# Phase 1 of a two-phase encoder block: gate branch one step behind attention, and a new order of weight loads

## The edit

The gate branch (vs, u, z_gmlp, statistics, spatial product) of step q runs in step s = q + 1, beside the attention work of step s, so the loop has a seventeenth pass with the gate branch alone. h then lives for two steps and gets a third buffer (in the spare weight slot, later in tmm). The buffers b and d swap their roles from step to step (X and Y). The w_in blocks are loaded as v, q, k, vs, u, z instead of vs, u, v, z, q, k. w_ada is loaded whole into eight places in four weight slots, its product is made by column groups on 32 partitions each, and the bias is added after the transposition. The mask of the scan is made on the chip, the rank-16 weights come in one load and are cast by ScalarE, and the pair mask is 128 wide. At the change of phase the slots get other weights (m_gla in the q/k slot, m_gmlp in v's, w_br_gla in vs's, w_br_gmlp in u's, w_out in z's), and their loads are placed as the products end.

```diff
-        wa = [flat(w).bitcast(F32)[:, k * 2 * D:(k + 1) * 2 * D] for w in (Wst, Wqk) for k in range(2)]
+        wa = [flat(w).bitcast(F32)[:, k * 2 * D:(k + 1) * 2 * D] for w in (Wst, Wzm, Wu, Wvs) for k in range(2)]
...
+        def hbuf(s):
+
+            if s % 3 < 2:
+                return hT[s % 3][:]
+            src = flat(Wst)[:, 4 * D:6 * D] if s < NST - 2 else tmm[0][:].bitcast(BF16)
+            return src.rearrange("p (k t) -> p k t", t=ST)
...
         def sp_setup(e):
             e.dma_start(out=scT[:], in_=cT[:, :, :]).then_inc(ld_sc, 16)
+            for k in range(2):
+                e.dma_start(out=xt[k], in_=xrows(st1(0)[1], k)).then_inc(x_ld[k], 16)
             for kc in range(8):
-                if kc >= 4:
-                    e.wait_ge(wa_mm, kc - 3)
-                e.dma_start(out=wa[kc % 4], in_=w_ada[kc * 128:(kc + 1) * 128, 0:2 * D]).then_inc(wa_ld[kc % 4], 16)
-                if kc == 3:
-                    for k in range(2):
-                        e.dma_start(out=xt[k], in_=xrows(st1(0)[1], k)).then_inc(x_ld[k], 16)
-                    e.dma_start(out=bada2, in_=b_ada[0:1, 0:2 * D].broadcast_to([2, 2 * D])).then_inc(ld_c, 16)
+                e.dma_start(out=wa[kc], in_=w_ada[kc * 128:(kc + 1) * 128, 0:2 * D]).then_inc(wa_ld[kc], 16)
+                if kc == 2:
+                    e.dma_start(out=bT[:], in_=bT_d[:, :]).then_inc(ld_c, 16)
                     e.dma_start(out=ngT[:], in_=ngT_d[:, :]).then_inc(ld_c, 16)
-                    e.dma_start(out=i2[:], in_=i2_d[:, :]).then_inc(ld_c, 16)
+                    e.dma_start(out=sel8[:], in_=sel8_d[:, :]).then_inc(ld_c, 16)
+                    e.dma_start(out=wra32, in_=wra_d[:, :, :]).then_inc(ld_wra, 16)
                     for dn in range(2):
                         e.dma_start(out=A4[dn], in_=A4_d[dn][:, :]).then_inc(ld_a4, 16)
                     e.dma_start(out=lorow[:], in_=lo_d[:, :]).then_inc(ld_a4, 16)
+
+        def sp_late(e):
...
                 if s == NST - 1:
-                    e.wait_ge(p_zm, 2 * NST)
-                    w_load(Wzm, W_BG, W_BG)
+                    load_h(e, 0)
                     load_v(e, 0)
                     load_sb(e, 0)
-                if s < NST:
-                    g = st1(s)[1]
-                    e.wait_ge(a_v, 2 * s + 2)
-                    e.dma_start(out=vsc[g], in_=flat(vb[s % 2])).then_inc(st_v[s % 2], 16)
-                if s == NST - 1:
-                    e.wait_ge(p_v, 2 * NST)
-                    w_load(Wv, W_BM, W_BM)
                 if s == NST - 1:
                     e.wait_ge(p_k, NST)
-                    w_load(Wqk, W_O, W_O)
+                    w_load(e, Wqk, W_ML)
+                    e.wait_ge(p_v, 2 * NST)
+                    w_load(e, Wv, W_MM)
+                if 1 <= s < NST:
+                    v_store(s)
+            e.wait_ge(p_vs, 2 * NST)
+            w_load(e, Wvs, W_BG)
+            load_pr(e, 0)
+            e.wait_ge(p_u, 2 * NST)
+            w_load(e, Wu, W_BM)
...
+            e.memset(mask65[:].rearrange("p (m t) -> p m t", t=65)[:, :, 0:1], 0.0).then_inc(g_init, 1)
+            e.wait_ge(wa_ld[6], 16)
+            for w, c0, s in ((Wv, C_V, ld_wv), (Wqk, C_Q, ld_wqk), (Wvs, C_VS, ld_wvs), (Wu, C_U, ld_wu),
+                             (Wzm, C_ZM, ld_wzm)):
                 if w is Wqk:
-                    e.wait_ge(wa_mm, 8)
                     for n in range(2):
                         e.dma_start(out=w[:, :, H[n]], in_=w_in_v[:, :, c0 + n * 512:c0 + (n + 1) * 512]
                                     ).then_inc((s, ld_wk)[n], 16)
                 else:
+                    if w is Wvs:
+                        e.wait_ge(wa_mm, 8)
                     e.dma_start(out=w[:], in_=w_in_v[:, :, c0:c0 + 1024]).then_inc(s, 16)
 
         def pool_phase1(e):
@@ -470,32 +501,32 @@
                      (W_O, w_out.rearrange("(kc p) n -> p kc n", p=128)))
             for s in range(1, 11):
                 w, src = casts[(s - 1) // 2]
...
-            e.wait_ge(ld_id, 32)
-            trans_h(0)
+            e.wait_ge(ld_id, 16)
+            trans_h(d, 0)
+            pe_setup(e)
             pe_mod(e)
-            for s in range(NST):
-                h, q = hT[s % 2], s - 1
+            for s in range(NST + 1):
+                q = s - 1
+                X, Y = ((b, d), (d, b))[s % 2]
+                h, hq = hbuf(s), hbuf(q)
                 if s < NST:
                     if s == 0:
-                        e.wait_ge(ld_wra, 48)
+                        e.wait_ge(c_wra, 3)
                     else:
                         e.wait_ge(a_v, 2 * s)
                     e.wait_ge(d_h, s + 1)
@@ -569,14 +606,12 @@
                         ins = e.matmul(P[a][0:96, 0:ST], lhsT=Wra[:, kc, :], rhs=h[:, kc, :],
                                        start=(kc == 0), stop=(kc == 7))
                     ins.then_inc(p_ra, 1)
-                    if s == 0:
+                if q >= 0:
+                    if q == 0:
+                        pe_rowsum(e)
                         e.wait_ge(ld_wvs, 16)
-                    else:
-                        e.wait_ge(d_q, s)
-                    tm(b, Wvs, h, 0).then_inc(p_vs, 1)
-                    if s == 0:
-                        pe_rowsum(e)
-                if q >= 0:
+                    e.wait_ge(d_q, s)
+                    tm(X, Wvs, hq, 0).then_inc(p_vs, 1)
                     pe_kt(e, q)
                 if s < NST:
                     e.wait_ge(d_ra, s + 1)
@@ -584,28 +619,32 @@
                         e.wait_ge(d_kf, q + 1)
                     else:
                         e.wait_ge(m_alpha, 4)
-                    z(d, 0).then_inc(p_zf, 1)
+                    z(Y, 0).then_inc(p_zf, 1)
                     z(a, 1).then_inc(p_zb, 1)
-                    e.wait_ge(a_vs, 2 * s + 1)
-                    tm(b, Wvs, h, 1).then_inc(p_vs, 1)
-                if q >= 0:
+                if q >= 0:
+                    e.wait_ge(a_vs, 2 * q + 1)
+                    tm(X, Wvs, hq, 1).then_inc(p_vs, 1)
                     e.wait_ge(a_kt, q + 1)
                     e.wait_ge(a_v, 2 * q + 2)
                     pe_kv(e, q, 1)
-                if s < NST:
-                    if s == 0:
+                    if q == 0:
                         e.wait_ge(ld_wu, 16)
-                    e.wait_ge(a_ex, 2 * s + 1)
-                    fm(d, Wu, h, 0).then_inc(p_u, 1)
-                    e.wait_ge(a_ex, 2 * s + 2)
-                    fm(a, Wu, h, 512).then_inc(p_u, 1)
+                    if s < NST:
+                        e.wait_ge(a_ex, 2 * s + 1)
+                    else:
+                        e.wait_ge(d_kf, NST)
+                    fm(Y, Wu, hq, 0).then_inc(p_u, 1)
+                    if s < NST:
+                        e.wait_ge(a_ex, 2 * s + 2)
+                    fm(a, Wu, hq, 512).then_inc(p_u, 1)
+                if s < NST:
                     if s == 0:
                         e.wait_ge(ld_wv, 16)
-                        e.wait_ge(b_bb, 8)
+                        e.wait_ge(m_tr, 3)
                     else:
                         e.wait_ge(d_T, n_state(q, 0) + 1)
                     if s == GATE_S + 8:
-                        e.wait_ge(g_init, 8)
+                        e.wait_ge(g_init, 9)
                         e.wait_ge(d_ga, 16)
                         for n in range(2):
                             for i in range(2):
@@ -614,40 +653,51 @@
                         ins.then_inc(p_gt, 1)
                         e.wait_ge(d_gt, 1)
                     tm(c, Wv, h, 0).then_inc(p_v, 1)
+                if q >= 0:
+                    if q == 0:
+                        e.wait_ge(ld_wzm, 16)
+                    e.wait_ge(a_vs, 2 * q + 2)
+                    fm(X, Wzm, hq, 0).then_inc(p_zm, 1)
+                    e.wait_ge(a_u, 2 * q + 1)
+                if s + 1 < NST:
+                    if q < 0:
+                        e.wait_ge(a_ex, 1)
+                    trans_h(Y, s + 1)
+                if q >= 0:
+                    e.wait_ge(a_u, 2 * q + 2)
+                    fm(a, Wzm, hq, 512).then_inc(p_zm, 1)
+                    if has_kv(q, 1):
+                        e.wait_ge(a_v, 2 * s + 1)
+                        pe_kv(e, q, 0)
+                if s < NST:
                     if s == 0:
-                        e.wait_ge(ld_wzm, 16)
-                    e.wait_ge(a_vs, 2 * s + 2)
-                    fm(b, Wzm, h, 0).then_inc(p_zm, 1)
-                    e.wait_ge(a_u, 2 * s + 1)
-                    if s + 1 < NST:
-                        trans_h(s + 1)
-                    e.wait_ge(a_u, 2 * s + 2)
-                    fm(a, Wzm, h, 512).then_inc(p_zm, 1)
-                if q >= 0 and has_kv(q, 1):
-                    e.wait_ge(a_v, 2 * s + 1)
-                    pe_kv(e, q, 0)
-                if s < NST:
-                    if s == 0:
+                        e.wait_ge(a_ex, 2)
```

(146 more changed lines are left out.)

307 lines of the change are left out of this document (166 added, 141 removed).

## What the kernel has to compute

```python
h = rmsnorm(x, norm_g) * (1 + scale) + shift      # shift, scale, gate = silu(c) @ w_ada + b_ada
q, k, v, z_gla, ra_f, ra_b, u, vs, z_gmlp, m_gla, m_gmlp = split(h @ w_in)   # 1024 -> 8224 columns
log_a = max(log_sigmoid(ra @ alpha_w + alpha_b) / 16, -1.25)                 # forward and backward
o = gla_chunked(q, k, v, log_a_f) + flip(gla_chunked(flip(q), flip(k), flip(v), flip(log_a_b), strict))
y_gla = (rmsnorm_heads(o) * silu(z_gla)) @ w_br_gla
vs = layernorm(gelu(vs))                          # per chunk of 128 tokens, 8 groups:
sg = einsum('gts,bnsgc->bntgc', gmlp_ws, vs) + gmlp_bs
y_gmlp = (gelu(u) * sg * silu(z_gmlp)) @ w_br_gmlp
out = rmsnorm(x + gate * ((sigmoid(m_gla) * y_gla + sigmoid(m_gmlp) * y_gmlp) @ w_out), final_g)
```

## The kernel as it stood

| | |
|---|---|
| time, median of 3 | 1569.44 us (1569.21 to 1610.23) |
| profiled execution, slowest core's span | 1565.7 us (cores 1559.0 to 1565.7) |
| TensorE busy | 1457.9 us, 93% |
| VectorE busy | 946.8 us, 60% |
| ScalarE busy | 820.3 us, 52% |
| HBM read, written | 158.99 MB, 79.18 MB |
| chain that ended last | TensorE 69%, VectorE 12%, issue (a wait for nothing that the profile shows) 6%, ScalarE 6%, DMA 5% |

### Profiler output for the unedited kernel

How to read it: one execution, slowest core, us unless ns; L and a number is a source line. 1 busy time by engine, 2 the same in 40 slices (tenths; PEclk the granted TensorE clock), 3 DMA queues, 4 the chain that set the end, 5 groups by cost and what they waited for, 6 DMA issues and landing times.

```text
span 1565.7 us, 29924 instructions; the slowest of 8 cores (1559.0 to 1565.7 us)
## 1 busy us (share of the span) xinstructions
PE 1457.9 (93%) x11468; PEld 1072.0 (68%) x11468; DVE 946.8 (60%) x1392; ACT 820.3 (52%) x1205; POOL 35.2 (2%) x63
## 2 busy tenths in 40 slices
PE   5749999999999999999899999999999999999996
PEld 0327766777767676676577778877778777787774
DVE  1136888888888788888734554445544446544454
ACT  1134766667666666666435444455444554444541
POOL 1100000000000000000000000000000000000000
PEclk9779999999999999999999999999999999999998
DMA  9994556555655432224972332223323133322211
GB/s 256 195 160 106 144 147 159 144 164 162 169 156 144 120 122 104 88 106 155 329 223 95 135 135 82 89 102 128 135 96 125 72 127 135 122 96 82 101 55 54
DMA packets 63853, 208.16 MB, mean 133 GB/s; under 512 B 10134, under 2 KB 12182, under 8 KB 57822
## 3 DMA queue, kind: packets, MB, share of 16 engines
q1 hardware_dynamic: 48304, 184.77, 33.9%
q0 software_dynamic: 15408, 21.47, 10.6%
HBM read 158.99 MB, written 79.18 MB: 152 GB/s over the span
## 4 chain that ended last, share of the span: by engine, by line
PE 69%; DVE 12%; issue 6%; ACT 6%; DMA 5%; another core or an unknown queue 1%; DVEq 0%; ACTq 0%; SPq 0%; POOL 0%; POOLq 0%
PE ps L663 28%; PE ps L656 14%; PE ps L530 12%; PE ps L523 8%; DVE qk L1104 3%; DMA W<-w_in 3%; DVE G L1180 3%; DMA W<-w_ada 2%; DVE tmm L1314 1%; DVE T L1087 1%; DVE gu L1172 1%; DVE T L1283 1%; ACT Cb L872 1%; ACT G L926 1%
## 5 line engine op out<-in xcount | busy, mean ns | idle before, releaser
L530 PE MATMUL ps<-hT,W 128*128 128x256 bf16 x3072 | 352.3, 274 | 34.6 <-ACT G L926 19.4
L530 PEld LDWEIGHTS ps<-hT,W 128*128 128x128 bf16 x3072 | 300.7, 98 | 82.3 <-issue 39.3
L523 PE MATMUL ps<-W,hT 128*128 128x512 bf16 x1024 | 234.5, 382 | 14.7 <-DMA W<-w_in 13.0
L663 PE MATMUL ps<-hT,W 128*128 128x256 bf16 x2048 | 229.0, 273 | 2.0 <-DVE wsT L1306 1.7
L663 PEld LDWEIGHTS ps<-hT,W 128*128 128x128 bf16 x2048 | 199.4, 98 | 28.7 <-issue 3.2
L1350 DVE SCALAR_TENSOR_TENSOR qk<-qk,ps 128x1024 f32<-128x1024 f32 x32 | 39.1, 1221 | 245.4 <-PE ps L663 245.4
L523 PEld LDWEIGHTS ps<-W,hT 128*128 128x128 bf16 x1024 | 99.7, 98 | 126.1 <-issue 21.1
L656 PE MATMUL ps<-W,hT 128*128 128x512 bf16 x512 | 118.6, 386 | 4.8 <-DVE tmm L1314 3.2
L656 PE MATMUL ps<-W,vb 128*128 128x512 bf16 x512 | 117.2, 383 | 6.0 <-DVE T L1283 3.1
L663 PE MATMUL ps<-Cf,W 128*128 128x256 bf16 x1024 | 114.4, 273 | 0.0
L663 PEld LDWEIGHTS ps<-Cf,W 128*128 128x128 bf16 x1024 | 100.2, 98 | 11.6
(11 more groups left out here) (168 smaller groups left out, 2210.8 us busy)
## 6 DMA issues: line engine op xcount, KB each, us to landing
xt<-x SPq DMA_DIRECT2D x32, 512.0 KB, 5.1
s_qk<-qk SPq DMA_DIRECT2D x16, 1024.0 KB, 7.0
xt<-s_qk SPq DMA_DIRECT2D x16, 1024.0 KB, 5.4
W<-s_wst SPq DMA_DIRECT2D x6, 2048.0 KB, 11.8
W<-w_ada SPq DMA_DIRECT2D x8, 1024.0 KB, 16.3
W<-w_in POOLq DMA_DIRECT2D x4, 2048.0 KB, 50.6
s_hts<-hT SPq DMA_DIRECT2D x16, 512.0 KB, 2.7
s_v<-vb SPq DMA_DIRECT2D x16, 512.0 KB, 2.6
```

The lines of the kernel that those rows point to most:

```text
L523: ins = e.matmul(P[pr][:, H[n]], lhsT=h[:, kc, k * 128:(k + 1) * 128], rhs=W[:, kc, H[n]], start=(kc == 0), stop=(kc == 7))
L530: ins = e.matmul(P[pr][:, m * ST:(m + 1) * ST], lhsT=W[:, kc, c0 + m * 128:c0 + (m + 1) * 128], rhs=h[:, kc, :], start=(kc == 0), stop=(kc ...
L663: ins = e.matmul(P[pr][:, m * ST:(m + 1) * ST], lhsT=W[:, kc, c0 + m * 128:c0 + (m + 1) * 128], rhs=h[:, kc, :], start=(kc == 0), stop=(kc ...
```

## Expected

The prediction took TensorE's waits in phase 1, for weights at the start and for Silu and k scaling in steady steps, as the loss: 1569.4 - 20 - 18 - 1, about 1530 us, between 1515 and 1550.

## On the chip

The edit saved 1.6% of the run time.

The changed kernel takes 1544.5 us at the median, the kernel before 1569.67 us in the runs made beside it: a ratio of 0.9835, with a 95% interval of 0.9819 to 0.9852. The ratio leaves out the executions in which one die ran at a lower granted clock and took longer (one of the four here, at 0.957 on its two slowest cores). The kernel is faster by 1.65%, which is less than 2%: the forecast had given 0.70 to more than 2% and 0.27 to this outcome. The time lies in the range that was given (1515 to 1550 us) and 14 us above the forecast of 1530 us.

The account below looks back on a forecast made before the run.

Parts of the forecast that it names:

- the three terms of the sum: Gains forecast in phase 1 and after it: start 20 us, steady steps 18 us, change of phase 1 us.
- The third: Change of phase: 1 us gained, with weights loading earlier but a thin seventeenth step.
- Start: forecast 20 us: Start of phase 1: about 16 us from work done before the last weights, some 4 us from weights starting sooner.
- The first: Start: about nine of ten products of a step done when the z weights arrive, instead of five; about 16 us.
- The second: Start: w_ada without reused slots and without wide constant loads lets the weights start some 4 us sooner.
- Steady steps: forecast 18 us: Steady steps of phase 1: two TensorE waits go; 18 of 25 us counted, as VectorE is busy about 85%.
- both waits: TensorE's steady-step waits: 16.1 us for the Silu behind the q product, 8.5 us for k scaling ahead of decay products.
- the second wait: Steady steps: 8.5 us in 12 waits ahead of the decay products, to go with k scaled before the rank-16 copy.
- Change of phase: forecast 1 us: Between phases 1 and 2: weights load earlier, but few products hide the latencies; 1 us gained.
- The fear: Change of phase: the seventeenth step's six products must hide Gelu, statistics and Silu latencies; only 1 us gain counted.
- The way in which it could have been slower: Phase 1: 15 steps stall 3 us more each, the last 10 us; about 1604 us; chance 0.03 for over 2% slower.

## Review

### Why the prediction was right in its range and wrong in its sum

The main cause of the 25 us is in the steady steps of phase 1, which give 13.8 us of it. The q product no longer stands behind the Silu of z_gmlp's first half, since the two are written into different PSUM buffers. With a wait for that Silu put back ahead of q, 13 steps took 545.4 us instead of 535.2. With VectorE's scaling of the state T also back ahead of the k scalings they took 549.0 us, as long as in the kernel before.

The range held although two of the three terms of the sum were too high, by 16.4 and 4.2 us. The third was too low by 6.6 us, for reasons that the forecast did not have, and that brought the time within 14 us of it: this part was luck.

- **Start: forecast 20 us, measured 3.6 us. This is the step that failed.** The forecast had two terms, 16 us of work done sooner and 4 us of earlier weights. The first supposed that the last wait would be for the z weights, with nine of ten products done. On the slowest core it was for u's, at 122.22 us, when only six products and some small work were done (v, q, k and vs), against five at 117.02 us before. From there to the opening of step 2, without step 1's gate branch, it was 31.4 us, against 40.2 before: 8.8 us ahead, not 16. The forecast also took the wait that ends at 117.02 us for q's. It is z's; q follows at about 126.4 us and waits for no weight. The order of the loads did matter: with the old order in the changed kernel step 2 opened at 168.0 us instead of 153.6, and the kernel took 1556.64 us. The second came true for the first load, issued 5.7 us sooner, and was lost again behind it: the last wait ended 5.2 us later. Four blocks took 87.9 us instead of 77.0. Most of that is the two half-wide q/k loads, which now stood ahead of weights that are awaited. With q/k in one load u started at 115.70 us, which is 6.5 us of the 10.9 us back, and the kernel took 1537.69 us, 4 to 7 us less; in the kernel before, where those loads come last, the same edit changed nothing (ratio 1.0013 [0.9997, 1.0029]). The rest of the 10.9 us stays open. "The bytes hardly change" was true and not enough: their order and the width of a load's rows counted.
- **The slowest core decides.** In the changed kernel u starts between 109.22 and 122.22 us on the eight cores, where the last long wait before ended between 111.96 and 117.02 us. At step 2 the cores are 11.7 us apart (141.9 to 153.6 us). In the mean over the cores the start gained 7 us, on the slowest one 3.6. That is a reading of one profiled execution of each kernel. Before, the cores were 4.1 us apart at step 2; the changed kernel with q/k in one load had them 10.1 us apart, and with the old load order 6.8 us. Why they part stays open.
- **Steady steps: forecast 18 us, measured 13.8 us.** That both waits would go was right. What comes in their place was put too low: by the trace a step is now held by VectorE's chain up to h of the next step, for which q waits up to 1.0 us, and with other short gaps it takes 40.8 us instead of 41.9. "Perfetto Trace Analysis" of the Trainium skill, on matmuls, advises to let independent groups of matmuls go round different PSUM banks, so that the emptying of one overlaps the next; these traces agree, with 10.2 us for a wait put back where the shared buffer had made it.
- **The reason given for the second wait was wrong.** The second wait was 8.5 us ahead of the products that make the decays. The forecast laid its end to k being scaled ahead of the copy of the rank-16 product. With that order kept and T's scaling (1.38 us) back in front, the wait was there again, 8.8 us in 13 times. And alone it cost nothing (535.4 us for the 13 steps): it is worth 3.6 us only beside the Silu wait.
- **Change of phase: forecast 1 us, measured 7.6 us** (6.4 us in the mean over the cores). The fear was a thin last pass with too few products to hide the chain of Gelu, statistics and Silu. The trace shows one wait of 0.9 us for a Gelu in that pass. What went away, by the two traces: the wait of 2.1 us for the last Silu, those of 0.6 and 1.3 us for copies of k, 1.1 us ahead of the last decay products and 1.7 us for the second masked attention tile, and the slow clock at the second z_gla product, whose 16 matmuls took 6.55 us before and take 3.62 us now. New are waits of 0.9, 0.6, 0.4 and 0.2 us. That sums to 7.6 us on the slowest core. The Silu wait is the one part that a run tried: with it put back the stretch took 91.0 us in the mean over the cores instead of 88.1. The full clock is seen on two cores only; on the other six it still fell, to between 0.91 and 0.94. The rest was not tried apart.
- **The way in which it could have been slower** (a stall of 3 us more in each step, behind h and VectorE) did not come. The wait behind h that it named did, with less than 1 us per step, below what was taken away.

### What to carry to other kernels

At a start that waits for weights, write down which block ends the last wait and what is done by then, for the order as it will be; an early issue is no gain if narrower loads are ahead in the same queue. Two waits in one step needn't add: take one away and look whether others of the same chain have grown, and compare the length of the step, not the list of waits. When work is moved to another step to gain overlap, look first at which shared buffer made the wait: here that buffer was 10.2 of the 13.8 us of the steady steps. And compare all cores before a figure of one is used: the slowest core's share of a gain can be half of the mean.

### What the runs showed of the hardware that was not expected

- In the casting queue, packets of 1.32 KB in the mean took 182 ns of a DMA engine each (0.925 x 16 x 28 us / 2279) and those of 2.02 KB took 237 ns, on the slowest cores of two runs. Over all cores it was 183 ns for 1.46 KB and 228 ns for 2.02 KB. A block of 1024 columns fetched in two halves ended 8.2 us later than in one load (27.4 against 19.2 us after v's start), and 6 us later in the mean over the cores (24.0 against 18.0).
- Under the same program the cores get their weights at quite different times. The u product of the changed kernel starts at 109.22 us on core 2 and at 122.22 us on core 3; in the run with the Silu wait it is 116.69 us on core 4 and 126.36 us on core 0.
- The 13 steady steps are the same to 0.2 us on all cores and in every run that leaves their instructions alone: 535.2 us in the changed kernel, 535.4 us with the q/k weights in one load, with the old load order, and also with T's scaling put back. A difference of 0.1% can be read there from one trace, where the time of the whole kernel has an interval of 0.3%.
